# The last three gathered expert rows: two in pieces and one whole, in place of three in pieces

**Profiler page.** The page is one execution under the profiler, slowest core; times in us unless marked ns, Lnnn a source line. Parts: engine busy times, 40 slices in busy tenths (PEclk is TensorE's granted clock), DMA queues, the critical chain, the costliest instruction groups (busy, mean ns, idle before and its releaser), DMA issues.

```text
span 237.3 us, 4525 instructions; the slowest of 8 cores (234.9 to 237.3 us)
## 1 busy us (share of the span) xinstructions
PE 154.4 (65%) x1866; PEld 104.9 (44%) x1866; DVE 144.9 (61%) x351; ACT 55.9 (24%) x108; POOL 79.7 (34%) x67
## 2 busy tenths in 40 slices
PE   0589999599999997977685710366433333323985
PEld 0169999499789876625563410011000000000231
DVE  1645499999669654413249479888655554545571
ACT  2471525407731322341012110311000000000010
POOL 2049462455440000000044770147845423860000
PEclk9999999979999999979999555555555555555799
DMA  6999999999999999999999999999999999999991
GB/s 132 307 308 345 327 344 334 349 341 341 334 344 319 355 337 331 312 330 343 323 345 337 319 330 336 336 337 337 341 345 347 333 336 334 341 330 344 318 300 37
DMA packets 11308, 76.17 MB, mean 321 GB/s; under 512 B 1360, under 2 KB 1648, under 8 KB 2456
## 3 DMA queue, kind: packets, MB, share of 16 engines
q1 hardware_dynamic: 6200, 42.32, 53.6%
q0 software_dynamic: 5088, 33.56, 42.0%
HBM read 75.74 MB, written 0.13 MB: 320 GB/s over the span
## 4 chain that ended last, share of the span: by engine, by line
DMA 40%; PE 33%; DVE 15%; issue 6%; POOL 4%; ACT 1%; SPq 0%; POOLq 0%; DVEq 0%; ACTq 0%
DMA ring<-in_experts,vm 24%; DMA ring<-in_weights 16%; PE kv L883 10%; PE kv L885 5%; PE own L931 4%; PE kv L931 4%; DVE mkbuf L565 3%; DVE ring L845 3%; PE kv L1117 2%; POOL ring L351 2%; DVE wlo L483 2%; POOL ring L354 2%; PE misc L977 1%; PE misc L1024 1%; PE misc L1035 1%
## 5 line engine op out<-in xcount | busy, mean ns | idle before, releaser
L1117 PE MATMUL kv<-ring,vm 128*32 128x256 f32 x256 | 33.3, 598 | 54.5 <-DVE vm L835 53.7
L845 DVE SCALAR_TENSOR_TENSOR ring<-ring,xT 128x1024 f32<-128x1024 f32 x32 | 39.1, 1222 | 22.4 <-DMA ring<-in_experts,vm 22.4
L351 POOL DMA_INDIRECT ring<-in_experts,vm x29 | 34.6, 1194 | 33.7 <-PE kv L1117 24.3
L1117 PEld LDWEIGHTS kv<-ring,vm 128*32 128x32 f32 x256 | 7.5, 136 | 81.3 <-issue 78.7
L301 POOL TENSOR_TENSOR wlo<-ring,whi 128x704 fp32r<-128x704 f32 x8 | 17.9, 2233 | 29.4 <-ACT whi L374 15.8
L471 ACT ACTIVATE vm<-vm 128x1 f32<-128x1 f32 x32 | 6.5, 203 | 74.3 <-DVE ring L845 74.3
L337 POOL TENSOR_TENSOR xT<-hbuf,rb 128x256 f32<-128x256 f32 x4 | 2.8, 726 | 52.2 <-DVEq L740 52.2
L483 DVE TENSOR_TENSOR wlo<-ring,whi 128x1344 fp32r<-128x1344 f32 x8 | 16.2, 2022 | 5.6 <-ACT whi L374 3.5
L931 PE MATMUL own<-ring,hbuf 128*32 128x128 f32 x512 | 16.4, 274 | 3.0 <-issue 2.0
L835 DVE TENSOR_SCALAR vm<-pack,vm 128x32 f32<-128x32 f32 x32 | 13.0, 406 | 8.7 <-ACT vm L471 8.7
L931 PEld LDWEIGHTS own<-ring,hbuf 128*32 128x32 f32 x512 | 13.8, 110 | 6.7 <-issue 4.5
(11 more groups left out here) (227 smaller groups left out, 257.3 us busy)
## 6 DMA issues: line engine op xcount, KB each, us to landing
ring<-in_weights SPq DMA_DIRECT2D x38, 1024.0 KB, 20.4
xT<-in_xT SPq DMA_DIRECT2D x1, 1024.0 KB, 6.9
mkbuf<-in_keysT SPq DMA_DIRECT2D x1, 1024.0 KB, 23.5
ring<-in_experts,vm POOLq DMA_INDIRECT x38, 26.4
out<-nat SPq DMA_DIRECT2D x2, 64.0 KB, 2.0
pack<-in_pack SPq DMA_DIRECT2D x1, 127.0 KB, 2.9
angles<-in_angles SPq DMA_DIRECT2D x2, 32.0 KB, 20.7
smask<-in_smask SPq DMA_DIRECT2D x1, 32.0 KB, 20.3
```

The source lines that it names most:

```text
L351: P.indirect_dma_start(gring[:, slot, :], None, a["experts"], bass.IndirectOffsetOnAxis(ap=expert[:, grp, k:k + 1], axis=0)).then_inc(S("r ...
L845: V.scalar_tensor_tensor(out=down, in0=down, scalar=1.0, in1=xrep, op0=ALU.mult, op1=ALU.mult, accum_out=dots[:, i:i + 1]).then_inc(S("dot ...
L1117: last = mm(acc[OWN * j:OWN * j + OWN, :], spread[:, i % SPREADS, :], gring[:, slot, at:at + COLS], start=False, stop=i == GATHERS - 1)
```

**Starting point.**

| | before |
|---|---|
| time, median of 3 (lowest to highest) | 240.2 us (239.88 to 241.21) |
| profiled execution: time | 239.14 us |
| profiled execution: span of the slowest core | 237.3 us |
| spans of the 8 cores | 234.9 to 237.3 us |
| VectorE dots, L845 | 32 x 1222 ns |
| TensorE products of the gathers, L1117 | 256 instructions, 598 ns mean |
| GpSimd issues of the pieces, L354 | 9, 1187 ns mean |
| DMA share of the last 40th of the span | 1 tenth (9 in all others but the first) |
| chain that ended last: DMA of the expert rows | 24% of the span |

**Computes.**

```python
def one_chunk(args):
    xc, ec, gc = args
    u = w_down[ec]
    a = jax.nn.gelu(jnp.einsum('cd,chkd->chk', xc, u), approximate=False)
    vv = w_up[ec]
    return jnp.einsum('chk,chkd->cd', gc * a, vv)
```

**Patch.** Gather 29 is no longer cut. The pieces are now six: lower half of 30, lower half of 31, row 29 whole, upper half of 30, and the upper half of 31 in two pieces of 512 columns. ScalarE and VectorE take the dots in the order 0 to 28, 30, 31, 29 (DOTS); TensorE keeps the order 0 to 31 of its products, and waits for the weights of a gather by its place in DOTS. FILL stays on the same gathers, 26 to 29.

```diff
@@ -75,15 +75,16 @@
     CON[_n] = (_at, _w)
     _at += _w
 NCON = _at
-LAST = GATHERS - 3
+LAST = GATHERS - 2
 COLS = D // GH
 
 
 
-PIECES = [("down", LAST + k, 0, D) for k in range(3)] + [("up", LAST + k, D, D) for k in range(2)]
-PIECES += [("col%d" % j, GATHERS - 1, D + COLS * j, COLS) for j in range(GH)]
+PIECES = [("down", LAST, 0, D), ("down", LAST + 1, 0, D), ("row", LAST - 1, 0, EXPERT), ("up", LAST, D, D)]
+PIECES += [("part%d" % h, LAST + 1, D + 2 * COLS * h, 2 * COLS) for h in range(2)]
+DOTS = list(range(LAST - 1)) + [LAST, LAST + 1, LAST - 1]
 SPREADS = 3
-FILL = {LAST - 3: (512,), LAST - 2: (512, 512), LAST - 1: (512,) * 5, LAST: (256,)}
+FILL = {LAST - 4: (512,), LAST - 3: (512, 512), LAST - 2: (512,) * 5, LAST - 1: (256,)}
 GF = 32
 GHALF = 64
 
@@ -347,7 +348,7 @@
                     pool.wait_ge(S("own_done"), len(OWN_ORDER))
                 if i >= GRING:
                     pool.wait_ge(S("up_done"), i - GRING + 1)
-                if i < LAST:
+                if i < LAST - 1:
                     P.indirect_dma_start(gring[:, slot, :], None, a["experts"],
                                          bass.IndirectOffsetOnAxis(ap=expert[:, grp, k:k + 1], axis=0)).then_inc(S("row%d" % slot), 16)
             for col, (name, i, at, n) in enumerate(PIECES):
@@ -466,8 +467,8 @@
             for grp in range(GROUPS):
                 act.wait_ge(S("top_ready"), grp + 1)
                 A(g[:, grp, :], g[:, grp, :], ACT.Exp, accum_out=total[:, grp:grp + 1]).then_inc(S("g_exp"), 1)
-            for i in range(GATHERS):
-                act.wait_ge(S("dot"), i + 1)
+            for n, i in enumerate(DOTS):
+                act.wait_ge(S("dot"), n + 1)
                 A(acted[:, i:i + 1], dots[:, i:i + 1], ACT.Gelu).then_inc(S("gelu"), 1)
 
 
@@ -826,25 +827,27 @@
             gates(0)
             gates(1)
 
-            def weigh(i):
+            def weigh(n, i):
 
                 grp, k = divmod(i, TOPK)
-                dve.wait_ge(S("gelu"), i + 1)
-                if i >= SPREADS:
-                    dve.wait_ge(S("up_done"), i - SPREADS + 1)
-                V.tensor_scalar(spread[:, i % SPREADS, :], const("sel"), acted[:, i:i + 1], g[:, grp, k:k + 1], ALU.mult, ALU.mult).then_inc(S("spread"), 1)
+                dve.wait_ge(S("gelu"), n + 1)
+                if n >= SPREADS:
+                    dve.wait_ge(S("up_done"), n - SPREADS + 1)
+                V.tensor_scalar(spread[:, n % SPREADS, :], const("sel"), acted[:, i:i + 1], g[:, grp, k:k + 1], ALU.mult, ALU.mult).then_inc(S("spread"), 1)
 
             dve.wait_ge(S("xrep_ready"), 1)
-            for i in range(GATHERS):
+            for n, i in enumerate(DOTS):
                 slot = (i + EXPERT_SLOT0) % GRING
-                if i < LAST:
+                if i < LAST - 1:
                     dve.wait_ge(S("row%d" % slot), 16 * (i // GRING + 1))
+                elif i == LAST - 1:
+                    dve.wait_ge(S("row_of%d" % i), 16)
                 else:
                     dve.wait_ge(S("down_of%d" % i), 16)
                 down = gring[:, slot, 0:D]
                 V.scalar_tensor_tensor(out=down, in0=down, scalar=1.0, in1=xrep, op0=ALU.mult, op1=ALU.mult,
                                        accum_out=dots[:, i:i + 1]).then_inc(S("dot"), 1)
-                weigh(i)
+                weigh(n, i)
             for half in range(2):
                 rows = slice(64 * half, 64 * half + 64)
                 dve.wait_ge(S("half_done"), half + 1)
@@ -1105,22 +1108,25 @@
             pe.wait_ge(S("misc_free"), MISC["sc0"] + 1)
             for i in range(GATHERS):
                 slot = (i + EXPERT_SLOT0) % GRING
-                if i < LAST:
+                n = DOTS.index(i)
+                if i < LAST - 1:
                     pe.wait_ge(S("row%d" % slot), 16 * (i // GRING + 1))
-                elif i < GATHERS - 1:
+                elif i == LAST - 1:
+                    pe.wait_ge(S("row_of%d" % i), 16)
+                elif i == LAST:
                     pe.wait_ge(S("up_of%d" % i), 16)
-                pe.wait_ge(S("spread"), i + 1)
+                pe.wait_ge(S("spread"), n + 1)
                 for j in range(GH):
-                    if i == GATHERS - 1:
-                        pe.wait_ge(S("col%d_of%d" % (j, i)), 16)
+                    if i == GATHERS - 1 and j % 2 == 0:
+                        pe.wait_ge(S("part%d_of%d" % (j // 2, i)), 16)
                     at = D + COLS * j
-                    last = mm(acc[OWN * j:OWN * j + OWN, :], spread[:, i % SPREADS, :], gring[:, slot, at:at + COLS], start=False, stop=i == GATHERS - 1)
+                    last = mm(acc[OWN * j:OWN * j + OWN, :], spread[:, n % SPREADS, :], gring[:, slot, at:at + COLS], start=False, stop=i == GATHERS - 1)
                     if i == GATHERS - 1 and j % 2:
                         last.then_inc(S("half_done"), 1)
                 if i < GATHERS - 1:
                     last.then_inc(S("up_done"), 1)
-                for n in FILL.get(i, ()):
-                    mm(bank("sc0")[:, 0:n], ident[:], xwf[:, 0:n], start=True, stop=True)
+                for cols in FILL.get(i, ()):
+                    mm(bank("sc0")[:, 0:cols], ident[:], xwf[:, 0:cols], start=True, stop=True)
```

**After the run.** New time over old: 1.0080, so slower.

The changed kernel takes 241.78 us (median of 35 runs, 240.4 to 244.16) against 239.96 us (median of 35, 238.94 to 241.72) for the kernel before. The ratio is 1.0080, with a 95% interval of 1.0063 to 1.0097: 0.8% slower. The slowest run of the changed kernel, 244.16 us, fell into a slower state of the chip, and the ratio leaves it out.

The account below looks back on a forecast made before the run. The core was taken as bound by the gathers' transfers; products ending 1.1 us later, less 0.3 to 0.5 us from larger packets, gave net 0.7 us slower: 240.9 us, range 239.7 to 242.2.

Parts of the forecast that it names:

- Three fewer issues gain nothing: GpSimd's gather issues: three fewer gain nothing by themselves, as a piece issued near 203.7 us lands 27.5 us later.
- the last piece lands at about the same moment: End of the gathers' transfers: bytes behind row 28 stay 3.1 MB, last piece lands shortly before products end at 234.39.
- Row 29's products start 1.9 us after it lands: Row 29 lands near 231.1, only then its dot begins; its weights come about 1.9 us later, at 233.05.
- they start 1.87 us later than before: TensorE's first product of row 29: at 233.05 when its weights come, against 231.18 before.
- the last pieces no longer hold TensorE: TensorE does rows 29 to 31 and the fill in one go, 2.5 us, ending at 235.5, 1.1 us later.
- larger packets bring row 29 in earlier: Transfers behind row 28: whole packets in place of cut rows may bring row 29 in 0.3 to 0.5 us earlier.
- A fall of TensorE's clock costs about 1 us: TensorE idles 2.7 us after the fill, against 0.88; should its clock fall, last products cost about 1 us more.
- The strongest way to be faster: Fewer, larger packets shorten the transfers' tail by 2 us, row 29 lands near 229; 239.2 us; faster by over 0.5%: 0.12.
- The sum, 0.7 us: Whole kernel: products ending 1.1 us later, against row 29 arriving 0.3 to 0.5 us earlier; net 0.7 us slower.
- within half a per cent: Whole kernel's time: a change of at most 0.5% either way, given a chance of 0.55.
- the class that had been given a chance of 0.33: Whole kernel's time: slower by over 0.5%, chance 0.33.

**Why the prediction was right in direction and mechanism, and too small.**

The main cause of the measured 1.8 us: row 29 comes whole and behind the lower halves of 30 and 31, its dot is the last, and TensorE, which takes the rows in order, must wait for it and do three rows and a filling product behind it. With that wait alone taken away (the dot, Gelu and weights of row 29 left out, all transfers as changed) the kernel took 239.65 us, ratio 1.000 (0.9973 to 1.0026) to the kernel before, against 241.78 us and 1.008.

- *Three fewer issues gain nothing, as the backlog hides them, and the last piece lands at about the same moment.* Held in the time: with the six pieces and no wait it was that of before, not less. The last piece did land earlier, 9.06 and 9.17 us after the dot of row 28 began in the two profiles of the changed kernel, against 9.80 us before, but it was no longer what the end waited for.
- *Row 29's products start 1.9 us after it lands.* Held: 1.95 us on core 0, from 230.42 to 232.37.
- *So they start 1.87 us later than before (233.05 against 231.18).* Too much: the mean over the cores moved by 0.82 us (7.79 to 8.61 us from the dot of row 28). The prediction took its sum from the one core where TensorE waited longest for row 29's landing (0.88 us). On six of eight cores of the kernel before, TensorE was still filling when the upper half of row 29 arrived, so part of the delay replaced filling. This term was the one summed furthest from what the cores showed.
- *Some of it comes back, as the last pieces no longer hold TensorE, and larger packets bring row 29 in earlier, 0.3 to 0.5 us.* The packets' term held in size: the whole row 29 was complete 6.51 and 6.62 us after the dot of row 28 began (6.67 us with the dot of row 29 left out), where in the kernel before its upper half, with as many bytes ahead of it, was complete after 7.10 us. That larger packets are the reason, and not the smaller number of transfers, is not shown. The tail was to be 0.7 us shorter (2.5 us of products, against 3.2 before on the core summed). At full clock it took 3.18 or 3.19 us, counted to the end of the last copy, against 3.18 to 3.67 before; in the mean over the cores it went from 3.43 to 3.37 us only, the one core at half clock included. So the end of the last copy came out 0.76 us later in the mean, next to the 0.7 us forecast, by luck: the start of the products moved by less than summed, and the tail shortened by less.
- *A fall of TensorE's clock costs about 1 us, as a risk apart.* This was left out of the likeliest value, and it happened: on one core of eight in each of two profiles of the changed kernel. It cost 1.45 us (3.76 us in place of 2.31) and 1.55 us (3.86), and both times that core was the slowest, which is the one that is timed. Without these two cores the last copy ended at 11.68 and 11.69 us rather than 11.98 and 11.97. What it added to the time differs: in the second profile the next core was 2.6 us shorter, so the whole 1.55 us counted; in the first another core, whose row 28 had landed late and whose clock was kept in the tail, was only 0.2 us shorter, so the fall cost 0.2 us at most. How often it decided in the other executions is not known. With TensorE's filling behind row 28 cut from ten instructions to six, so that TensorE idled 2.24 to 3.77 us, five of eight cores lost the clock. The Trainium skill, in "TensorE: Matmul & The Clock Gate" (Part 1: The HAM clock gate), says that an idle TensorE is brought down to 1.2 GHz and a busy one up to 2.4; the traces agree, with 0.50 and 1.00 granted.
- *The strongest way to be faster: the tail of the transfers 2 us shorter.* It did not come. Row 29 landed from 5.7 to 7.5 us after the dot of row 28 began; the most that removing the wait gave was a draw.
- *The sum, 0.7 us, and "within half a per cent" as the likeliest.* Measured 1.8 us and 0.8%, 0.63 to 0.97%, which lies in the class that had been given a chance of 0.33. In the means of the executions the time rose by 1.9 us: 1.30 for the mean core, 0.24 as the slowest stands further from the mean, and 0.34 outside the spans. Of the 1.30, the later copy is 0.76, and 0.14 the two stores (below). The rest, near 0.4, the profiles do not place: in them 0.45 us lies ahead of the dot of row 28, where of all that was changed only GpSimd's issues of the pieces fall, and where the kernels' means scatter from 222.85 to 223.39 us anyway. The same rest is there with the wait taken away, where the last copy ended 0.51 us earlier than before and the mean span was the same, so it does not seem to come from the wait. The 0.34 outside the spans is open too: it was 0.54 with row 29 cut in two again, and nothing with its dot left out.

Not tried: row 30's products ahead of row 29's on TensorE, which would shorten the queue behind the late weights.

**What to carry to other kernels.**

When several last loads share one bandwidth, let the operand with the longest chain behind it land first; bytes behind a whole load come at the same time, but its dependent work starts only when all of it is there. Before a delay is summed on one core, look at what each core was waiting for: here filler work hid some of the delay on six of eight cores. A new idle stretch of TensorE ahead of the last products can have a second price, the clock, and in both profiles here it fell on the core that is timed; what it adds there depends on how far behind the next core is.

**What the runs showed of the hardware.**

The length of the idle time alone did not decide whether the clock fell: in the two profiles of the changed kernel it fell on a core that had waited 2.13 us (0.3 us after the wait) and on one that waited 2.34 us (0.2 us before the wait ended), and with the filling behind row 28 cut from ten instructions to six it was kept through the tail after waits of 3.22 and 3.09 us on two cores.

Two stores close together cost a little. In the kernel before, where the halves of the accumulator became complete 0.66 us apart, 2.40 to 2.45 us lie between the end of the last copy and the end of the span; where both copies ran back to back, as on all cores of the changed kernel, 2.59 to 2.69 us, since the second store's issue (0.59 us) waits for that of the first (0.53 us): it began at 237.15 on core 0, the copy having ended at 237.01. At times the second issue took much longer: 1.67 to 1.78 us on four of eight cores in the profile without the filling behind row 29, and 1.22 to 1.37 us on four cores in the one with the filling behind row 28 shortened. Why is open.

The 16 DMA engines do not finish together. On core 0 their mean busy share falls from 0.78 at 229 us to 0.37, 0.17 and 0.03 in the three following microseconds, and the rate from 307 to 152, 70 and 12 GB/s. The Trainium skill, in "DMA: Bandwidth & Descriptors" (Why a DMA increments its semaphore by 16 and not by 1), says that these engines finish independently and only the full count means that all data is there; the falling share agrees with it, and so do the semaphore's updates: those of row 29's one transfer on core 0 came over 4.8 us.
